# Input transfers from tensors of their own, and two queues for the first pieces

**Trace summary.** How to read it: one execution, slowest core, us unless ns; L and a number is a source line. 1 busy time by engine, 2 the same in 40 slices (tenths; PEclk the granted TensorE clock), 3 DMA queues, 4 the chain that set the end, 5 groups by cost and what they waited for, 6 DMA issues and landing times.

```text
span 418.8 us, 4801 instructions; the slowest of 8 cores (412.9 to 418.8 us)
## 1 busy us (share of the span) xinstructions
PE 323.9 (77%) x1743; PEld 180.2 (43%) x1743; DVE 219.3 (52%) x508; ACT 135.5 (32%) x318; POOL 84.3 (20%) x88
## 2 busy tenths in 40 slices
PE   0999999999999999999843575607666075797876
PEld 0776676776555597665531110101100010264543
DVE  1669432433847881222647973597336864434434
ACT  3563551543549751202211332203211031121211
POOL 0099000000000000000174164204323052330000
PEclk9999999999999999999995595558555585589999
DMA  7999999938498999999499999999999999999994
GB/s 175 268 341 318 288 280 291 301 141 277 156 291 246 329 311 347 322 333 330 149 286 323 335 336 324 345 333 337 334 338 321 331 339 335 320 334 331 342 329 172
DMA packets 15719, 125.01 MB, mean 299 GB/s; under 512 B 1872, under 2 KB 2128, under 8 KB 4176
## 3 DMA queue, kind: packets, MB, share of 16 engines
q0 software_dynamic: 9648, 68.16, 48.9%
q1 hardware_dynamic: 5904, 56.54, 42.5%
q10 hardware_dynamic: 144, 0.01, 0.0%
HBM read 124.44 MB, written 0.26 MB: 298 GB/s over the span
## 4 chain that ended last, share of the span: by engine, by line
PE 49%; DMA 34%; DVE 11%; issue 4%; ACT 1%; POOL 1%; POOLq 0%; DVEq 0%; ACTq 0%
DMA ring<-in_uv,chosen 17%; PE wide_bank L434 15%; PE wide_bank L422 14%; DMA ring<-in_uv,chosen_last 9%; DMA region_d<-in_uv,chosen 6%; PE wide_bank L816 3%; PE wide_bank L453 3%; PE wide_bank L658 2%; PE wide_bank L470 2%; DMA ring<-in_w 2%; DVE region_c L1445 2%; PE wide_bank L821 1%; PE wide_bank L666 1%; DVE top_i L1320 1%; PE wide_bank L513 1%
## 5 line engine op out<-in xcount | busy, mean ns | idle before, releaser
L816 PE MATMUL wide_bank<-ring,diag 128*64 128x512 f32 x140 | 47.7, 775 | 37.8 <-ACT diag L828 34.4
L434 PE MATMUL wide_bank<-x_part,w_part 128*128 128x512 f32 x240 | 60.4, 409 | 11.4 <-DVE x_part L1151 11.4
L1445 DVE CUSTOM_DVE_ANT_0 region_c<-ring,wide_bank 128x1024 f32<-128x1024 f32 x36 | 43.9, 1221 | 37.5 <-DMA ring<-in_uv,chosen 35.2
L1058 ACT ACTIVATE region_b<-region_b,small 128x1 f32<-128x1 f32 x64 | 18.8, 294 | 131.8 <-DVE region_b L1445 128.2
L434 PEld LDWEIGHTS wide_bank<-x_part,w_part 128*128 128x128 f32 x240 | 46.2, 196 | 24.2 <-DVE x_part L1151 11.4
L404 POOL DMA_INDIRECT ring<-in_uv,chosen x35 | 33.7, 964 | 57.6 <-PE wide_bank L816 52.1
L404 POOL DMA_INDIRECT squares<-in_uv,chosen x5 | 4.8, 956 | 184.6 <-DVE chosen L1370 164.4
L816 PEld LDWEIGHTS wide_bank<-ring,diag 128*64 128x64 f32 x140 | 9.7, 162 | 69.1 <-issue 68.7
L422 PE MATMUL wide_bank<-ring,region_e 128*64 128x256 f32 (+1 forms) x280 | 33.3, 390 | 0.0
L1076 DVE TENSOR_TENSOR w_part<-ring,w_part 128x1024 fp32r<-128x1024 f32 x10 | 14.4, 1443 | 30.0 <-ACT w_part L828 29.8
L821 PEld LDWEIGHTS wide_bank<-consts 128*128 128x128 f32 x192 | 23.9, 200 | 13.9 <-issue 13.9
(11 more groups left out here) (261 smaller groups left out, 479.1 us busy)
## 6 DMA issues: line engine op xcount, KB each, us to landing
ring<-in_w SPq DMA_DIRECT2D x14, 2048.0 KB, 16.7
region_c<-in_w SPq DMA_DIRECT2D x2, 2048.0 KB, 18.7
ring<-in_w SPq DMA_DIRECT2D x2, 1536.0 KB, 13.6
ring<-in_w SPq DMA_DIRECT2D x2, 1152.0 KB, 9.3
ring<-in_w SPq DMA_DIRECT2D x4, 512.0 KB, 11.8
ring<-in_xtok SPq DMA_DIRECT2D x1, 2048.0 KB, 9.9
region_b<-in_w SPq DMA_DIRECT2D x1, 2048.0 KB, 10.2
region_a<-in_w SPq DMA_DIRECT2D x1, 2048.0 KB, 15.4
```

The costliest lines, as they stand in the source:

```text
L434: last = mm(bank[2 + k % 2], key_parts(k)[a][:, c * P:(c + 1) * P], x_part[b][:, c, :], start=(c == 0 and n == 0), stop=(c == DC - 1 and n ...
L816: last = mm(bank[7][g * OWN:(g + 1) * OWN, :], valued[:, i % DIAGONALS, :], expert_rows(i)[:, D + g * HALF:D + (g + 1) * HALF], start=(i = ...
L1058: nc.scalar.activation(gelu[:, i:i + 1], dots[:, i:i + 1], ACT.Gelu, scale=small[:, 6:7]).then_inc(gelued, 1)
L1445: v.tensor_tensor_reduce(product, expert_rows(i)[:, 0:D], wide_bank[0][:], 1.0, 0.0, ALU.mult, ALU.add, dots[:, i:i + 1]).then_inc(dotted, 1)
```

**Old kernel.**

| | before |
|---|---|
| device time, median of 3 runs | 418.7 us |
| the profiled execution: its own time | 420.68 us |
| its span, slowest core | 418.8 us |
| spans of the 8 cores | 412.9 to 418.8 us |
| busy PE, DVE, ACT, POOL | 323.9, 219.3, 135.5, 84.3 us |
| chain that ended last, by engine | PE 49%, DMA 34%, DVE 11%, issue 4% |
| queue 1 (SyncE and the weights) | 56.54 MB |
| queue 0 (gathers and the bias) | 68.16 MB |
| HBM over the span | 298 GB/s |

**Reference program.**

```python
def rms_norm(x, g):
    xf = x.astype(jnp.float32)
    y = xf * lax.rsqrt(jnp.mean(xf * xf, axis=-1, keepdims=True) + EPS)
    return (y * g.astype(jnp.float32)).astype(x.dtype)
...
        h = rms_norm(x, attn_norm[l])
        proj = jnp.einsum('bsd,dc->bsc', h, w_in[l])
        qa, ka, va, cq, ckv, kr, gates = split_cols(proj, IN_SPLITS)
...
        ya = diff_attention(qa, ka, va, rel_bias, lam)
...
        yb = causal_attention(jnp.transpose(qb, (0, 2, 1, 3)), jnp.transpose(kb, (0, 2, 1, 3)),
                              jnp.transpose(vb, (0, 2, 1, 3)))
...
        merged = g[:, :, 0] * ya + g[:, :, 1] * yb
        x = x + jnp.einsum('bsd,de->bse', merged, w_out[l])

        h2 = rms_norm(x, ffn_norm[l])
        x = x + peer(h2, peer_w_query[l], peer_sub_keys[l], peer_u[l], peer_v[l])
```

**Patch.** Every weight tensor, every piece of x and each of the first four pieces of key weights becomes a DRAM tensor of its own, where all weights were slots of one tensor and x was one. The first two pieces of key weights are no longer issued by SyncE in turn with x, but by ScalarE, with the norm weights between them.

```diff
--- before.py
+++ after.py
@@ -81,7 +81,6 @@
          ("va1", "0"), ("mla0", "b"), ("mla1", "2"), ("uv", "s"), ("keys", "k"), ("da0", "a"), ("da1", "c"),
          ("out0", "3"), ("out1", "1"), ("query0", "0"), ("query1", "e"), ("query2", "2"), ("query3", "c"))
 HOME = dict(LOADS, x="0", ka0="1")
-WEIGHTS = ["ka0"] + [name for name, _ in LOADS if name not in ("xtok", "keys")]
 
 
 X_PARTS = (0, 1, 2, 4, 6, DC)
@@ -340,17 +339,16 @@
         @block.sync
         def _(sp):
 
-            for n, part in ((1, 0), (0, 0), (0, 1), (1, 1), (0, 2), (0, 3), (0, 4), (1, 2), (1, 3)):
+            for n, part in ((0, 0), (0, 1), (0, 2), (0, 3), (0, 4), (1, 2), (1, 3)):
                 if (n, part) == (1, 2):
                     sp.dma_start(hoT, dram["x_ownT"][:, :, :]).then_inc(own_in, 16)
                 cols = slice(*(T * c for c in X_PARTS[part:part + 2])) if n == 0 else slice(part * D, (part + 1) * D)
-                sp.dma_start(ring[n][:, cols], (dram["xT"], dram["w"][0])[n][:, cols]).then_inc((x_in, ka_in)[n][part], 16)
+                source = dram[f"{('x', 'ka')[n]}_part{part}"]
+                sp.dma_start(ring[n][:, cols], source[:, :]).then_inc((x_in, ka_in)[n][part], 16)
             for name, home in LOADS:
                 for wait in freed.get(name, ()):
                     sp.wait_ge(*wait)
-                source = dram[name] if name in ("xtok", "keys") else dram["w"][WEIGHTS.index(name)]
-                width = WIDTH.get(name, SLOT)
-                sp.dma_start(homes[home][:, 0:width], source[:, 0:width]).then_inc(home_in[home], 16)
+                sp.dma_start(homes[home][:, 0:WIDTH.get(name, SLOT)], dram[f"w_{name}"][:, :]).then_inc(home_in[home], 16)
                 if name == "qa0":
                     sp.dma_start(turns, dram["turns"][:, :]).then_inc(turns_in, 16)
                     sp.dma_start(consts[:, G_COLS:], dram["consts"][:, :]).then_inc(consts_in, 16)
@@ -872,7 +870,9 @@
                 nc.scalar.activation(logits[:, a % 4, :], logits[:, a % 4, :], ACT.Exp, bias=nhigh[:, a:a + 1],
                                      accum_out=total[:, a:a + 1]).then_inc(exped, 1)
 
+            act.dma_start(ring[1][:, 0:D], dram["ka_part0"][:, :]).then_inc(ka_in[0], 16)
             act.dma_start(consts[:, 0:G_COLS], dram["gains"][:, :]).then_inc(first_in, 16)
+            act.dma_start(ring[1][:, D:2 * D], dram["ka_part1"][:, :]).then_inc(ka_in[1], 16)
 
             act.preload_act_table_set(LOG_EXP_TABLES)
 
@@ -1522,9 +1522,10 @@
                     ("query", slots(a["peer_w_query"][0], 2, 4))):
         for n, part in enumerate(x):
             weights[f"{name}{n}"] = part
-    w = np.zeros((len(WEIGHTS), P, SLOT), np.float32)
-    for n, name in enumerate(WEIGHTS):
-        w[n, :, :weights[name].shape[1]] = weights[name]
+
+    ka_first = weights.pop("ka0")
+    loads = {f"w_{name}": w for name, w in weights.items()}
+    loads.update({f"ka_part{n}": ka_first[:, n * D:(n + 1) * D] for n in range(4)})
 
     def cols(v):
         return v.reshape(-1, P).T
@@ -1545,11 +1546,12 @@
 
     x = a["x"][0]
     xT = x.T.reshape(DC, P, T).transpose(1, 0, 2)
-    shared = {"w": w, "xT": np.ascontiguousarray(xT.reshape(P, DC * T)),
-              "keys": np.ascontiguousarray(a["peer_sub_keys"][0].reshape(2 * PEER_HEADS, KEYS, P).transpose(2, 0, 1)
+    loads.update({f"x_part{n}": xT[:, X_PARTS[n]:X_PARTS[n + 1]].reshape(P, -1) for n in range(len(X_PARTS) - 1)})
+    shared = {"w_keys": np.ascontiguousarray(a["peer_sub_keys"][0].reshape(2 * PEER_HEADS, KEYS, P).transpose(2, 0, 1)
                                            ).reshape(P, -1),
-              "xtok": np.ascontiguousarray(x.reshape(TB, P, D).transpose(1, 0, 2).reshape(P, TB * D)),
-              "uv": np.concatenate([a["peer_u"][0], a["peer_v"][0]], axis=1)}
+              "w_xtok": np.ascontiguousarray(x.reshape(TB, P, D).transpose(1, 0, 2).reshape(P, TB * D)),
+              "uv": np.concatenate([a["peer_u"][0], a["peer_v"][0]], axis=1),
+              **{name: np.ascontiguousarray(w, dtype=np.float32) for name, w in loads.items()}}
 
     rel_bias = np.concatenate([a["rel_bias"], np.full((1, DA_HEADS), NEG, np.float32)], axis=0)
     ffn = by_half(np.repeat(a["ffn_norm"][0][None], OWN, axis=0))
```

**Effect.** The kernel needs nearly the same time, 0.41% more.

The changed kernel takes 420.7 us (median of 4 runs, 420.41 to 421.0) against 418.67 us before: a ratio of 1.0041, with a 95% interval of 1.0028 to 1.0054, so 1.2 to 2.3 us slower. The prediction was 418.2 us in a range of 416.4 to 419.9 us, and the time lies above it. One remark on the numbers of all that follows: times are those of executions that were not disturbed by a lower granted clock on a die, mean spans are taken over all cores of the dies that were not disturbed, in every execution on record, and the profiles of two experiments (the queues alone, the second piece back on SyncE) were disturbed only from the attention stages on, far behind the stretch read here.

A forecast was written before the change was run, and what follows sets the result against it. The prediction took the start, the late first key-weight pieces ahead of TensorE's unbroken chain, as what reaches the end. Counting half of ScalarE's 0.97 us wait as won gave 418.7 - 0.5 = 418.2 us, range 416.4 to 419.9 us.

The forecast's parts named there:

- That the head reaches the end: First 25 us: TensorE's chain is unbroken for long afterwards, so what is won or lost reaches the end almost whole.
- That a second queue hides the slow start: First transfers, 130 GB/s at 4 to 5 us: if this is one queue's latency, a second queue hides some.
- That the second piece comes in time: Second piece of key weights: ScalarE's 0.97 us wait before 11.69 us goes, half of it counted, 0.5 us won.
- The rival that was named: First piece of key weights shares engines with x, lands 1.3 us later: 420.0 us; slower by over 0.2% had chance 0.26.
- That separate tensors matter little: Start of the transfers: reading pieces cut out of longer rows may be a little of the slow start; no size given.

The follow-up runs named there:

- the queues alone: Kernel before, with its one weight and one x tensor; only the first two key-weight pieces move to ScalarE's queue, around the norm weights: 424.3 us against 420.36 us.

**Why the prediction was wrong.**

**The main cause of the 2.0 us is the move of the two pieces of key weights to a queue of their own beside x: they share the DMA engines with x, and the second piece comes 1.44 us later.** With separate tensors and the old single queue the kernel took 419.9 us against 420.4 us for the kernel before on that chip; with the old tensors and the two queues it took 424.3 us. The times from a core's first to its last instruction, on the mean of the cores, say the same: 415.9 us, against 416.5 us before and 419.6 us with the two queues. The change holds the sum of a gain (the tensors) and a larger loss (the queues).

**That the head reaches the end: right as far as the runs show.** The prediction said that whatever is won or lost in the first 25 us reaches the end almost whole, as TensorE's chain is unbroken behind it. From the end of the first 48 products to the first gather it is 181.8 us on all eight cores after and on seven before, and the end of those products moved by +1.63 us on the mean of the cores, inside the 1.2 to 2.3 us of the measured loss. Behind the first gather the two profiles differ by about as much the other way (all that follows those products took 392.0 us before and 390.6 us after, on the mean of the cores), so the match of the two numbers is in part luck. Within one profile the step holds: before, the three cores whose 48 products were over at 22.1 to 22.4 us ended at 412.9 to 413.4 us, and the five at 24.3 to 26.2 us ended at 417.4 to 418.8 us.

**That a second queue hides the slow start: wrong, and this is the step that failed.** The prediction took the low rate of the first microseconds (130 GB/s at 4 to 5 us, 391 GB/s at 9 to 10 us) for a latency of one queue. With two queues and the old tensors the rate from 2 to 7 us was 143 GB/s on the mean of the cores, against 185 GB/s before with one queue; with separate tensors it was 223 GB/s on one queue and 243 GB/s on two, a difference smaller than that between cores. The cores of before differed widely (108 to 294 GB/s), but no core with separate tensors was under 186 GB/s in any run. The page "DMA: Bandwidth & Descriptors" of the Trainium skill says, under "Issuing engines are not separate DMA queues", that transfers of all issuing engines run on the same 16 engines and interleave, so that a second issuer saves only issue time; the traces here agree, as two queues with the old tensors were no faster than one (143 against 185 GB/s).

**That the second piece comes in time: wrong, and of the wrong sign.** The prediction counted 0.5 us won of a wait of ScalarE of 0.97 us. There was next to nothing to win there: before, TensorE started its seventh product 0.47 us after its sixth on the slowest core (0.46 us on the mean), where its slow steps are 0.43 us. The 2.6 us by which the 48 products there were slower than at their later pace were the clock's almost alone: twelve of the 47 steps were 426 ns or longer, together 2.7 us more than at 230 ns. And the change made the wait longer. The second piece was fourth in one queue, behind 1 MB; now it is the third transfer of the second queue, while all 2 MB of x stand in the first. On the slowest core of the change, from 2 to 7 us, each queue had about half of the engines' time (49.6 and 46.4%) and of the bytes (0.59 and 0.58 MB). ScalarE could start on it at 12.58 us instead of 11.14 us (means). TensorE's seventh product came at 15.04 us instead of 13.89 us (first product, 2.30 us for five intervals of the first six, and the step to the seventh, 1.78 against 0.46 us): +1.15 us. The other 0.48 us of the 1.63 are slower products behind that stop. With the second piece put back on SyncE alone, it came at 11.13 us and the end of the 48 products moved back by 0.76 us.

**The rival that was named: right in kind, wrong in its place.** It said that the first piece, sharing the engines with x, lands later by up to 1.3 us and the time is 420.0 us. The first piece came earlier (6.79 against 7.43 us), as the separate tensors made up for the company: on one queue with the same tensors it came at 5.75 us, 1.04 us sooner, ahead of x and not beside it. The gain was used up by the norm weights: they stood behind it in the queue, and VectorE, which needs them first, took up the low part at 9.02 us, 1.1 us after ScalarE had its high part (6.79 + 1.12). The first product moved by only 0.17 us.

**That separate tensors matter little: a term that was mis-sized.** The prediction gave them "a little". In the head they are worth 1.13 us (24.21 to 23.08 us, on different chips) with the old order, and 0.66 us (26.50 to 25.84 us) with two queues; in the time -0.4 us were measured and in the mean span of the cores -0.6 us, which is at the edge of what the executions resolve.

**The clock: a term that was left out.** In the first microseconds of work TensorE's products start 427 ns apart, which for 512 columns is its 1.2 GHz level, and later 227 ns apart, near its 2.4 GHz level; the clock column shows 1.00 for the first of these stretches too, so it is the intervals that tell. On the five cores of the change where the rise came last (18.6 to 20.0 us), the 42 products behind the stop took 11.3 to 12.0 us, on the other three 9.8 us. With TensorE kept busy with products of ones from 1 us to about 10 us, the clock was high for the first six products (1.65 us instead of 2.93), but behind the stop, in which TensorE idled 2.3 to 3.0 us, the granted clock fell on six of eight cores (0.56 to 0.59 on core 7) and seven or eight products were slow again. That kernel took 2.0 us more than before, as much as the change. The page "TensorE: Matmul & The Clock Gate" of the Trainium skill says under "HAM oscillation" that waits for data between groups of products let the clock fall back to half; the trace agrees on six cores, and on the other two the clock stayed up.

What stays open: whether it is the unbroken rows or the places in HBM that make separate tensors start faster; why the norm weights ahead of piece 0 bring the second piece 0.65 us sooner; how the loss of 0.48 us of slower products depends on the stop; and the sizes. The kernel before took 418.4 to 418.8 us in its timed executions on the first chip, but 420.68 us in its profiled one there, and 420.36 and 420.99 us on the two other chips, as much as the changed kernel took on the first; the changed kernel was not run on those. So single times do not tell kernels apart by less than about 2 us, and a mean over the eight cores of one profile before has cores from 22.1 to 26.2 us in it. The signs of the two halves of the change, the tensors and the queues, rest on the mean spans of the cores (-0.6 and +3.1 us) and on the heads (-1.13 and +2.29 us); these two heads add up to 1.16 us, against 1.63 us measured with both.

**What to carry to other kernels.**

When the first transfers of a kernel bound its start, count the bytes that are ahead of or beside each piece until it is complete, over all queues: here two queues with work shared the engines packet by packet (148 and 155 packets in the two microseconds in which the norm weights passed), so that the second queue moved nothing sooner in sum and delayed what was needed first. Keep the pieces in one queue in the order in which they are needed, and put beside them only what is small; even 12.5 KB of short rows, 144 packets, cost a place in the order. Before a wait of one engine is counted as a gain, look whether the engine that bounds the stretch waits too: ScalarE's 0.97 us cost TensorE next to nothing (0.47 against 0.43 us for the step). Test the layout and the queue of a change apart: here they had opposite signs.

**What the runs showed that was not expected.**

- Separate tensors for pieces that had been cut out of 16 KB rows brought the first 0.5 MB to ScalarE at 5.75 us instead of 7.43 us (means of 8 cores, one queue each).
- Norm weights of 12.5 KB, issued ahead of the first piece, delayed it by 1.5 us (8.26 against 6.79 us, means); they are 144 packets, as many as the piece of 0.5 MB itself.
- With TensorE kept busy from the start, an idle stretch of 2.3 to 3.0 us between its sixth and seventh product was followed by a fall of the granted clock to half on six of eight cores, and not on the other two, which idled 2.67 and 3.04 us, no less. On those two the products of ones had run into the first product without a gap; on the six TensorE had also idled 0.15 to 1.54 us there.
